# One first load for norm, input and weights, and the gate's bias off the matrix engine's long rows

### What is the reference?

```python
h = rmsnorm(x, ln_pre)                       # x: 1024 x 1024
q, k, v, z, fl = split(h @ w_in)             # 16 heads of 64
c = cumsum(log_sigmoid(fl + b_f))
o = softmax(mask(q k^T / 8 + c[t] - c[s])) @ v
y = (o * silu(z)) @ w_out
x = x + rmsnorm(y, ln_post)
gate = sigmoid(x @ w_gate + b_gate)          # 1024 x 1024 weights
out = x + (p @ w_ple) * gate
```

### What does the change do?

`norm`, the first 256 tokens of `x_t[0]` and the first 336 weight columns lie side by side in one array, `first`, and are loaded by one DMA, 600 columns for each of 128 partitions. The other pieces of `x_t` and the weight units lie contiguously in memory, piece by piece. Two runs of matmuls on ones (8 and 4) replace three. For the first two token tiles, chunk 0 takes all high-by-high products first, then those with the low weights, then those with the low input. Of the weight units of v's second chunk, two fewer are split ahead of chunk 0's copies out of PSUM (`EARLY_END`). At the end, the bias of the gate's first half is added by VectorE after the product, from a row broadcast to 128 partitions; the bias of the last quarter is still put into PSUM by TensorE, as two rounded rows. x1's first quarter is summed, transposed and split in two pieces of 128 columns, and the order around it changes.

```diff
-WARM_UP = (8, 2, 3)
+WARM_UP = (8, 4)
-EARLY_END = 2 * KK - 1
+EARLY_END = KK + 1
+X1_PARTS = (slice(0, P), slice(P, 2 * P), *(slice(n * 2 * P, (n + 1) * 2 * P) for n in range(1, 4)))
...
-    out += [("o_sum", h0), ("gate", h0), ("o_sum", h1), ("gate", h1)]
+    out += [("o_sum", h0), ("gate", h0), ("o_sum", h1), ("gate", h1), ("bias_split",)]
...
-    out += [("post_norm",), ("hi", UNIT["G", 0, 3])] + [("fill", "E", 0, n, k) for k in range(PK) for n in range(2)]
-    out += [("x1_sum", 0), ("x1_turn", 0), ("x1_sum", 1), ("x1_turn", 1), ("y_late",), ("x1_sum", 2)]
-    out += [("gate_bias", 0), ("x1_turn", 2), ("x1_split", 0), ("x1_sum", 3), ("x1_split", 1), ("gate_bias", 2)]
-    for q in range(QUARTERS):
-        out += [("group", "G", 0, 2 * q + k) for k in range(2)]
-        if q == 0:
-            out += [("x1_turn", 3), ("x1_split", 2), ("lo", UNIT["G", 0, 3]), ("x1_split", 3)]
-        split(("G", 1, q))
+    e_fill = [("fill", "E", 0, n, k) for k in range(PK) for n in range(2)]
+    out += [("post_norm",), ("hi", UNIT["G", 0, 3])] + e_fill[:-1]
+    out += [("x1_sum", 0), ("x1_turn", 0), ("x1_sum", 1), ("x1_turn", 1), e_fill[-1], ("x1_sum", 2), ("x1_turn", 2), ("gate_bias",)]
+    out += [("x1_split", 0), ("x1_split", 1), ("y_late",), ("x1_split", 2), ("x1_sum", 3), ("x1_sum", 4)]
+    out += [("hi", UNIT["G", 1, 0]), ("hi", UNIT["G", 1, 1]), ("lo", UNIT["G", 0, 3])] + [("group", "G", 0, k) for k in range(3)]
+    out += [("x1_turn", 3), ("x1_turn", 4), ("x1_split", 3), ("x1_split", 4), ("lo", UNIT["G", 1, 0]), ("lo", UNIT["G", 1, 1])]
+    out += [("group", "G", 0, k) for k in range(3, KT)]
+    split(("G", 1, 2), ("G", 1, 3))
+    out += [("g_bias",)]
...
-            sp.dma_start(w_raw(0)[:, FIRST_COLS], w_units[0, :, FIRST_COLS]).then_inc(w0_in, 16)
-            for part, landed in zip(FIRST_PARTS[1:], x0_in[1:]):
-                sp.dma_start(v[:, 0, part], x_t[0, :, part]).then_inc(landed, 16)
+            sp.dma_start(mask_sb[:, 0:HEAD_W], first).then_inc(first_in, 16)
+            for part, landed in zip(FIRST_PARTS[1:], x0_in):
+                load_piece(0, part, landed)
...
+                    if c == 0 and k == 0:
+                        early = FIRST_AT[1]
+                        for e, ready in zip((0, 1, 2), ((x0_hi, 1), (w0_lo, 1), (x0_lo, 1))):
+                            pe.wait_ge(*ready)
+                            if e == 0:
+                                pe.wait_ge(w0_hi, 1)
+                            for t in range(early):
+                                mm(ps[:, t, 0:w], (xh, xl)[S_HALF[e]][:, 0, t * P:(t + 1) * P], w_split(0, M_HALF[e])[:, 0:w],
+                                   start=(e == 0), stop=False)
...
-            for n, first in zip(WARM_UP, ((const_set, 1), (w0_in, 16), (x0_in[0], 16))):
-                pe.wait_ge(*first)
+            for n, go in zip(WARM_UP, ((const_set, 1), (first_in, 16))):
+                pe.wait_ge(*go)
...
-                    mm(ps[:, G_BANK[n], 0:part.stop - part.start], ones[0:1, :], row, start=True, stop=False)
+                    for row in (b_hi, b_lo):
+                        mm(ps[:, G_BANK[2], 0:2 * P], one_row, row, start=(row is b_hi), stop=False)
...
-            act.dma_start(v[:, 0, FIRST_PARTS[0]], x_t[0, :, FIRST_PARTS[0]]).then_inc(x0_in[0], 16)
-            act.dma_start(g_pre_sb[:], g_pre).then_inc(g_pre_in, 16)
...
-                    A(ycol[:, 3:4], ycol[:, 2:3], ACT.Sqrt).then_inc(ycol_act, 1)
+                    A(ycol[:, 3:4], ycol[:, 1:2], ACT.Sqrt, bias=ycol[:, 0:1]).then_inc(ycol_act, 1)
...
+                elif what == "g_bias":
+                    dve.wait_ge(g_ready, 1)
+                    dve.wait_ge(b_in, 16)
+                    tt(work[:, half(0)], ps[:, G_BANK[0]], b_first, ALU.add).then_inc(g_biased, 1)
```

More of the change, by code:

```diff
@@ L49 @@
 FIRST_PARTS = (slice(0, 2 * P), slice(2 * P, 4 * P), slice(4 * P, T))
-WARM_UP = (8, 2, 3)
+WARM_UP = (8, 4)
 FIRST_AT = tuple(part.start // P for part in FIRST_PARTS)
+HEAD_X = KT + FIRST_PARTS[0].stop
+HEAD_W = HEAD_X + CHUNK_W[0]
 X_PARTS = [FIRST_PARTS] + [(slice(0, HALF), slice(HALF, T))] * 3 + [(slice(0, T),)] * (KT - 4)
@@ L242, with build @@
 ORDER = order()
-def build(nc, x_t, x_n, xq, xq_t, p_t, mask, w_units, f_bias, g_pre, g_post, b_gate, scratch, rstd_row, out):
+def build(nc, first, x_t, x_n, xq, xq_t, p_t, mask, w_units, f_bias, g_post, b_gate, scratch, rstd_row, out):
     with ExitStack() as ctx:
@@ L342, in build @@
         x1, yg, work = v[:, 2], v[:, 3], v[:, 4]
-        xq_last, g_post_b, b_row, b_late = mask_sb, lc[:, 2], lc[0:1, 3, half(0)], kw
+        g_pre_sb, x0_first, w0_first = mask_sb[:, 0:KT], mask_sb[:, KT:HEAD_X], mask_sb[:, HEAD_X:HEAD_W]
+        xq_last, g_post_b, b_first, b_late = mask_sb, lc[:, 2], lc[:, 3, half(0)], kw
+        one_row, b_hi, b_lo = (pt[0:1, at:at + n] for at, n in ((2 * D - 3 * P, P), (2 * D - 2 * P, 2 * P), (2 * D, 2 * P)))
         x_in = [[sem(f"x_in{k}_{i}") for i in range(len(X_PARTS[k]))] for k in range(KT)]
@@ L347, in build @@
         cb_in = [sem(f"cb_in{j}") for j in range(STEPS)]
-        (g_pre_in, bf_in, xq_in, xq_t_in, p_in, mask_in, gates_out, xq_last_in, g_post_in, b_in, b_late_in, out_done) = map(sem, (
-            "g_pre_in", "bf_in", "xq_in", "xq_t_in", "p_in", "mask_in", "gates_out", "xq_last_in", "g_post_in", "b_in", "b_late_in",
+        (first_in, bf_in, xq_in, xq_t_in, p_in, mask_in, gates_out, xq_last_in, g_post_in, b_in, b_late_in, out_done) = map(sem, (
+            "first_in", "bf_in", "xq_in", "xq_t_in", "p_in", "mask_in", "gates_out", "xq_last_in", "g_post_in", "b_in", "b_late_in",
             "out_done"))
-        x0_in = [sem(f"x0_in{i}") for i in range(len(FIRST_PARTS))]
+        x0_in = [sem(f"x0_in{i}") for i in range(1, len(FIRST_PARTS))]
         row_in = [sem(f"row_in{r}") for r in range(STAGES)]
-        (x0_hi, x0_lo, w0_in, w0_hi, w0_lo, row_turned, rstd_out, rstd_in) = map(sem, (
-            "x0_hi", "x0_lo", "w0_in", "w0_hi", "w0_lo", "row_turned", "rstd_out", "rstd_in"))
+        (x0_hi, x0_lo, w0_hi, w0_lo, row_turned, rstd_out, rstd_in) = map(sem, (
+            "x0_hi", "x0_lo", "w0_hi", "w0_lo", "row_turned", "rstd_out", "rstd_in"))
         (zeros_set, const_set, x_hi, x_lo, squares, xq_scaled, xqt_hi, xqt_lo, xq_squared) = map(sem, (
@@ L369, in build @@
             "vs_hi", "vs_lo", "pv_done", "folded", "rinv_set", "o_summed", "oz_set", "oz_turned", "oz_hi", "oz_lo"))
-        (y_ready, y_squared, y_scaled, ycol_dve, ycol_act, x1_set, x1_turned, x1_hi, x1_lo, ple_ready, g_ready, g_biased, g_sig,
+        (y_ready, y_squared, y_scaled, ycol_dve, ycol_act, x1_set, x1_turned, x1_hi, x1_lo, ple_ready, g_ready, g_biased, bias_hi, bias_lo, g_sig,
          g_mul, g_add) = map(sem, (
              "y_ready", "y_squared", "y_scaled", "ycol_dve", "ycol_act", "x1_set", "x1_turned", "x1_hi", "x1_lo",
-             "ple_ready", "g_ready", "g_biased", "g_sig", "g_mul", "g_add"))
+             "ple_ready", "g_ready", "g_biased", "bias_hi", "bias_lo", "g_sig", "g_mul", "g_add"))
         block = ctx.enter_context(nc.Block())
@@ L445, in load_unit @@
                     sp.wait_ge(gate_dve, 6)
-                raw, unit = w_raw(u), w_units[u, :, 0:unit_width(u)]
+                raw, unit = w_raw(u), w_units[u, 0:P * unit_width(u)].rearrange("(p n) -> p n", p=P)
                 if len(raw.shape) == 3:
@@ L467, in load_rows, with load_piece @@
                 sp.dma_start(x_rows[t % STAGES], x_n[t]).then_inc(row_in[t % STAGES], 16)
-            sp.dma_start(w_raw(0)[:, FIRST_COLS], w_units[0, :, FIRST_COLS]).then_inc(w0_in, 16)
-            for part, landed in zip(FIRST_PARTS[1:], x0_in[1:]):
-                sp.dma_start(v[:, 0, part], x_t[0, :, part]).then_inc(landed, 16)
-            sp.dma_start(w_raw(0)[:, LATER_COLS], w_units[0, :, LATER_COLS]).then_inc(w_in[RAW_AT[0]], 16)
+            def load_piece(k, part, landed):
+                sp.dma_start(v[:, k, part], x_t[k, P * part.start:P * part.stop].rearrange("(p n) -> p n", p=P)).then_inc(landed, 16)
+            sp.dma_start(mask_sb[:, 0:HEAD_W], first).then_inc(first_in, 16)
+            for part, landed in zip(FIRST_PARTS[1:], x0_in):
+                load_piece(0, part, landed)
+            sp.dma_start(w_raw(0)[:, LATER_COLS], w_units[0, P * CHUNK_W[0]:2 * P * CHUNK_W[0]].rearrange("(p n) -> p n", p=P)
+                         ).then_inc(w_in[RAW_AT[0]], 16)
             for k in range(1, KT):
                 for part, landed in zip(X_PARTS[k], x_in[k]):
-                    sp.dma_start(v[:, k, part], x_t[k, :, part]).then_inc(landed, 16)
+                    load_piece(k, part, landed)
                 if k in (1, 3):
@@ L524, in _ @@
                     sp.wait_ge(logits_set, STEPS * PAIRS)
-                    sp.dma_start(b_row, b_gate[:, half(0)]).then_inc(b_in, 16)
+                    sp.dma_start(b_first, b_gate[:, half(0)].to_broadcast([P, HALF])).then_inc(b_in, 16)
             for n, part in enumerate(FINISH):
```

(103 more changed lines are left out.)

6 lines of the change are left out of this document (2 added, 4 removed).

### Where does the old version spend its time?

One profiled execution on the slowest core, in us unless ns is written; L12 is line 12 of the kernel. 1 busy time (PEld: TensorE's weight loads), 2 busy tenths in 40 slices (PEclk: granted clock), 3 DMA queues, 4 the chain that ended last, 5 costly groups with the idle time before them and its releaser, 6 DMA issues.

```text
span 290.4 us, 4232 instructions; the slowest of 8 cores (287.6 to 290.4 us)
## 1 busy us (share of the span) xinstructions
PE 284.1 (98%) x1578; PEld 248.9 (86%) x1578; DVE 149.1 (51%) x313; ACT 149.9 (52%) x263; POOL 124.7 (43%) x82
## 2 busy tenths in 40 slices
PE   6999999999999999999999999999999999999994
PEld 6999999999999988888787878878787878878684
DVE  1765231346451158571555547465555547455774
ACT  2763632843701377662571737454281656577481
POOL 2000000074300315483359392945659279899300
PEclk9999999999999999999999999999999999999999
DMA  5999398115708328932414244230612726889401
GB/s 133 334 320 325 144 248 282 56 47 153 204 25 321 113 73 272 305 111 58 160 34 166 91 148 110 72 110 7 207 41 78 177 72 194 290 186 344 167 0 72
DMA packets 19094, 45.37 MB, mean 156 GB/s; under 512 B 2161, under 2 KB 6129, under 8 KB 19074
## 3 DMA queue, kind: packets, MB, share of 16 engines
q1 hardware_dynamic: 18786, 44.97, 49.2%
q10 hardware_dynamic: 288, 0.14, 0.4%
HBM read 44.51 MB, written 0.59 MB: 155 GB/s over the span
## 4 chain that ended last, share of the span: by engine, by line
PE 96%; DMA 2%; DVE 0%; issue 0%; ACT 0%; DVEq 0%
PE ps L663 48%; PE ps L597 32%; PE ps L740 4%; PE ps L701 2%; PE ps L694 2%; DMA v<-x_t 2%; PE ps L721 2%; PE ps L718 1%; PE ps L747 1%; PE ps L763 1%; PE ps L609 1%; PE ps L769 0%; PE ps L751 0%; PE ps L680 0%; PE ps L617 0%; DVE v L1152 0%
## 5 line engine op out<-in xcount | busy, mean ns | idle before, releaser
L663 PE MATMUL ps<-xh,wsp_split 128*128 128x512 f32 x224 | 78.9, 408 | 0.0
L663 PEld LDWEIGHTS ps<-xh,wsp_split 128*128 128x128 f32 x224 | 42.2, 188 | 8.6
L597 PE MATMUL ps<-wsp_split,xh 128*128 128x336 f32 (+2 forms) x192 | 46.7, 329 | 0.1
L663 PE MATMUL ps<-xl_split,wsp_split 128*128 128x512 f32 x112 | 43.9, 392 | 0.0
L597 PEld LDWEIGHTS ps<-wsp_split,xh 128*128 128x128 f32 x192 | 34.6, 196 | 0.4 <-issue 0.4
L538 POOL TENSOR_TENSOR pt<-wraw,pt 128x768 fp32r<-128x768 f32 (+1 forms) x2 | 6.0, 2998 | 65.8 <-ACT pt L780 65.8
L538 POOL TENSOR_TENSOR wsp_split<-wsp,wsp_split 128x1024 fp32r<-128x1024 f32 x7 | 16.7, 2385 | 34.7 <-ACT wsp_split L780 34.7
L562 POOL TENSOR_TENSOR lc<-lc,mask_sb 128x512 f32<-128x512 f32 x24 | 31.3, 1332 | 0.7 <-DMA lc<-scratch 0.7
L597 PE MATMUL ps<-wsp_split,xl_split 128*128 128x336 f32 (+2 forms) x96 | 31.5, 328 | 0.0
L663 PEld LDWEIGHTS ps<-xl_split,wsp_split 128*128 128x128 f32 x112 | 21.2, 189 | 3.1
L892 ACT ACTIVATE lc<-lc,nmax 128x512 f32<-128x512 f32 x16 | 11.4, 715 | 23.8 <-DVE nmax L1066 23.8
(11 more groups left out here) (203 smaller groups left out, 625.5 us busy)
## 6 DMA issues: line engine op xcount, KB each, us to landing
wraw<-w_units SPq DMA_DIRECT2D x14, 512.0 KB, 5.3
lc<-x_n SPq DMA_DIRECT2D x8, 512.0 KB, 9.4
lc<-scratch SPq DMA_DIRECT2D x16, 256.0 KB, 4.1
wsp<-w_units SPq DMA_DIRECT2D x8, 512.0 KB, 3.4
xl<-w_units SPq DMA_DIRECT2D x7, 512.0 KB, 8.9
lc<-w_units SPq DMA_DIRECT2D x6, 512.0 KB, 5.2
v<-x_t SPq DMA_DIRECT2D x4, 512.0 KB, 10.8
lc<-scratch SPq DMA_DIRECT2D x16, 128.0 KB, 3.6
```

The costliest lines, as they stand in the source:

```text
L597: m = mm(ps[:, t, 0:w], (xh, xl)[S_HALF[e]][:, k, t * P:(t + 1) * P], w_split(u, M_HALF[e])[:, k % 2 * w:(k % 2 + 1) * w], start=(k == 0 a ...
L663: i = mm(to, lhs, rhs, start=(first and e == 0 and (kind != "G" or h == 1)), stop=(last and e == MMS - 1))
```

### How long did it take before?

| what | before |
|---|---|
| time, median of 3 runs | 294.53 us (293.09 to 294.84) |
| the profiled execution's own time | 293.03 us |
| its span, slowest core | 290.4 us (all cores 287.6 to 290.4) |
| TensorE busy | 284.1 us, 98% of the span |
| VectorE busy | 149.1 us (51%) |
| ScalarE busy | 149.9 us (52%) |
| chain that ended last | PE 96%, DMA 2% |
| granted TensorE clock | 0.999 over the span |
| bias matmuls, 1x512 and 1x256 in plain float32 | two passes each, 640 and 426 ns a pass |
| one sum of x1, 256 columns, VectorE | 0.48 us |
| one low half of x1, 256 columns, VectorE | 0.42 us |
| one low half of a weight unit, 1024 columns, VectorE | 1.22 us |
| three matmuls of a group of G, 512 and 256 columns | about 0.7 and 0.36 us |

### What did the forecast say?

TensorE, busy 98% of the span, was taken to bound the kernel. 0.3 us at the start, 1.0 at the end and up to 0.2 from a shorter norm chain made 1.5 us: 294.5 to 293.0 us, range 291.3 to 294.7 us.

### Did it help?

The edit cost 0.53% of the run time.

The changed kernel takes 294.9 us (median of 17 runs, 293.99 to 296.33), the kernel before 293.63 us in the same series (17 runs, 292.31 to 295.12). The ratio is 1.0053, 95% interval 1.0034 to 1.0071: slower by half a per cent, where 293.0 us and a gain of 0.5% were forecast. Each ratio in this document is taken against runs of the kernel before made beside it, and leaves out runs in which one die was slowed or the time lay over 1.5% above the kernel's fastest. The profiled execution took 295.23 us; its slowest core has a span of 293.5 us.

The account below looks back on a forecast made before the run.

Parts of the forecast that it names:

- the price of the bias: Ahead of the gate's product: bias matmuls of 1.12 and 0.69 us become two rounded rows, leaving about 0.25 us.
- The start: Up to the first real matmul: one load lands near 6.7 us, v begins near 8.9 us, gaining 0.3 us.
- The new end: From the gate's product to the kernel's end: the product starts 1.7 us sooner, leaving perhaps 1.0 us of gain.
- VectorE's splits: During the gate's product: VectorE's queue ends near 281.6 us, so the product ends about 1.2 us sooner, not 1.7.
- The way to the other side: Start: longer pause keeps TensorE at 1.2 GHz some 3 us longer, VectorE's finish queue eats the rest: 295.3 us.

### Why was the prediction wrong?

**The main cause of the loss.** The last quarter's bias enters PSUM as two rounded rows, and VectorE makes them in the stretch before the last output projection, by two copies and a subtraction of one partition. There GpSimd is subtracting weight halves (2.4 us each, several in a row), and these three VectorE instructions, which read and write SBUF only, don't run beside them: a copy of 128 elements took 5.37 us on the slowest core, the three took 3.0 to 6.1 us in all. Behind them waited the last low half of the attention's output; TensorE stood still for 1.3 us on three cores and 3.6 to 4.3 us on five, and on those five its granted clock fell to half, for 6.8 us on the slowest. With the bias as one plain float32 row instead, and all else of the change kept, the kernel took 290.73 us, 0.9924 of before. Put into the old kernel with their result unused, the three instructions raised its time to 298.14 us, 1.0168 of before. With GpSimd held back until the rows were made, the same copies took 0.20 and 0.27 us; the kernel still took 295.12 us, because the postponed subtractions then stopped the post-norm in the same way, for 2.3 us.

The Trainium skill, "SBUF — State Buffer", section "Who interferes with whom", says that copies of VectorE in a two-port mode contend with GpSimd, and its instructions with two SBUF inputs with a GpSimd instruction that reads SBUF, and that whichever issues second "fully blocks". The trace agrees in both kinds: 0.20 against 2.31 us for the copy, 0.41 against 2.44 us for the subtraction; whether the copy ran in a two-port mode no trace shows. The trace also shows more than a wait for one instruction: the 5.37 us copy waited for the rest of one of GpSimd's and for two more.

**The step that failed** is the price of the bias. The prediction counted the two rounded rows as TensorE work only, "about 0.25 us" in place of 1.12 and 0.69 us. On TensorE they measured 0.49 us, a miss of 0.24 us. Their making on VectorE had no term in the sum, neither as work nor as a wait, although the diff showed the new step ahead of the last low half. The timeline of before (its slowest core) could have warned of it:

```profile
265.50 0.51 DVE L1103 SCALAR_TENSOR_TENSOR oz<-ps,rinv,sz 128x64 f32<-128x64 f32 x2 [0.36 <-PE ps L747]
...
265.76 2.41 POOL L538 TENSOR_TENSOR xl_split<-xl,xh 128x1024 fp32r<-128x1024 f32 x1
...
267.59 0.29 DVE L1108 TENSOR_TENSOR qt<-ps,qt 128x128 fp32r<-128x128 f32 x1 [1.58 <-ACT qt L909]
...
268.58 2.41 POOL L538 TENSOR_TENSOR xl_split<-xl,xh 128x1024 fp32r<-128x1024 f32 x1 [0.41 <-ACT xh L780]
```

The new step goes between the first and the third of these rows, in 1.58 us in which VectorE was idle, and GpSimd subtracts through all of that time.

The forecast also counted from 294.5 us, the median of three runs; over 17 runs the kernel before took 293.63 us. From there the same sum gives 292.1 us, so the miss is 2.8 us and not the 1.9 us that the two times show. That the kernel still ended within 1% of before, as was held most likely, is luck: a gain of 0.8% and a loss of 1.3% nearly cancel, and neither stood in the sum with that size.

**The start was under-sized.** The first load was expected at 6.7 us and the first product at 8.9 us; they came at 3.5 to 5.0 us and at 5.6 to 6.7 us. 0.3 us of gain was put down, and the new start alone measured 1.5 us (291.31 against 293.03 us, ratio 0.9950). The last matmul of the last logits, late in the attention, moved by the same amount, from 253.6 to 252.0 us as a mean of the eight cores. The prediction took the landing from a load that had shared the queues with another engine's loads.

**The new end came out about right in size, by luck.** It was to give 1.0 us because TensorE would enter the gate's product 1.7 us sooner, with VectorE's splits taking part of it back. Without the rounded rows (one plain row of 0.69 us left instead) it was worth 1.0 to 1.3 us, with overlapping intervals. VectorE's splits do stand in the chain that ended last, as forecast. But on the nine of 16 cores where nothing stood in its way the product began 0.8 us sooner, counted from the last logits (18.2 against 19.0 us), and the kernel's last addition only 0.3 us sooner. On six others the earlier post-norm met GpSimd's last subtraction (a one-element operation of 0.57 to 1.57 us instead of 0.22, and up to 1.7 us of TensorE waiting). The larger part of the gain is that no core's clock fell in this stretch, where three of eight had. That had no term in the forecast, and which step of the new end brings it stays open.

**The way to the other side** that was named, a clock that stays low longer after the pause between the runs on ones, did not come. On the slowest core of after, matmuls of 336 columns followed each other every 0.15 us from 7 us on; on the slowest of before they took 0.28 us each up to 13.3 us. The clock did cost time, but at the other end of the kernel, behind a wait that the prediction did not have.

### What carries over to other kernels?

A small instruction moved to VectorE, if it copies within SBUF or reads two operands there, is priced by what GpSimd does at that moment: look in the timeline for GpSimd rows over the place where it goes, and count one or more of their durations, not its own. Put such work where nothing urgent stands behind it in the queue, or on ScalarE; holding GpSimd back only helps if its postponed work doesn't meet the next urgent step. And a wait of TensorE of a few microseconds can cost its length and part of it again, so compare the granted clock of all cores on both sides of it.

### What did the runs show of the hardware?

- A VectorE copy that meets back-to-back GpSimd subtractions may be passed over by them: on one core it waited through the rest of one and two more of 2.4 us (5.37 us), on three others it ended with the first (2.3 us). On the remaining four the three instructions got in one or two at a time as subtractions ended. Which of these happens differs from core to core in one execution.
- The size of the instruction did not matter: an operation on one element for each partition, with two inputs from SBUF, took 2.43 us beside a subtraction and 0.22 us without. Its neighbours with one SBUF tensor as input took 0.14 to 0.21 us beside a running subtraction, and two operations of 64 columns with one input in PSUM took 0.51 us together with GpSimd busy or idle.
- GpSimd was hardly slowed by VectorE: its single subtractions of 1024 columns stayed at 2.36 to 2.60 us in all of these stretches.
- ScalarE made the same copies in 0.29 and 0.40 us beside a running GpSimd subtraction.
- Waits of TensorE of 1.3 us left its granted clock at 1.00 on three cores; with waits of 3.6 to 4.3 us it fell to 0.50 on all five cores that had them. With waits of 2.6 to 2.8 us, with GpSimd paused, seven of eight cores fell and one did not.
- The clock also fell without any wait: on three of eight cores of the kernel before, TensorE was busy all through when the granted clock went to 0.50, behind plain float32 rows and transposes, and the core lost 1.5 us.
- One load of 300 KB with 2,400 contiguous bytes for each partition landed 3.0 us after its issue (2.8 to 4.2 us over the cores), where 168 KB in rows of a wider array had taken 3.4 to 5.5 us beside a second engine's loads. Which part of that is size, layout or the missing neighbour wasn't tried.
